# One decoder layer on one core: prompt attention in three batches, a convolution tile on ScalarE and GpSimd, value sums of four samples in one PSUM block

## What was changed

The prompt's attention runs in three batches: the first 128 query rows of all four heads, then the last 128 of heads 0 and 1, then of heads 2 and 3. Logits are made in place of the bias rows (`el`), which also take the turned probabilities; heads stand side by side in the value products. One of the three convolution tiles is multiplied on ScalarE (31 taps) and added on GpSimd (30 adds). The value sums of four samples are accumulated in one PSUM block, with probabilities laid out in zeroed rows (`smz`), and are copied and turned once. Several small operands of VectorE move to PSUM, and steps get new places.

```diff
-        SCORES_AT = {30.5: 0, 34: 1, 37.5: 2, 41: 3}
-        EXP_AT = {32: 0, 35: 1, 39: 2, 42: 3}
-        TURN_AT = {33.5: 0, 36.5: 1, 40.5: 2, 43.5: 3}
-        VALUES_AT = {35: 0, 38.5: 1, 42.5: 2}
-        NEW_AT, ROUTE_AT, TURN_SEL_AT, SPREAD_SEL_AT, TURN_MAX_AT, SPREAD_MAX_AT, EXPS_AT = 24, 26, 27, 28, 30, 31, 31
-        SUMS = ["m0", "m1", "m2", "m3", "m4", "m5", "d", "m6", "m7"]
-        SUMS_AT = {32: 0, 33.5: 1, 35.5: 2, 37: 3, 39: 4, 40.5: 5, 42: 6, 43: 7, 44: 8}
-        MEAN_CONV_AT, VAR_CONV_AT, DEN_AT = 41, 42.5, 43.5
+        SCORES_AT = {33: 0, 35: 1, 38.5: 2}
+        EXP_AT = {35: 0, 36: 1, 40: 2}
+        SCALE_AT = {35.5: 0, 37: 1, 40.5: 2}
+        TURN_AT = {36.5: 0, 40: 1, 41.5: 2}
+        VALUES_AT = {37.5: 0, 43: 1}
+        NEW_AT, ROUTE_AT, TURN_SEL_AT, SPREAD_SEL_AT, TURN_MAX_AT, SPREAD_MAX_AT, EXPS_AT = 24, 27, 29, 30, 33, 33.5, 34
+        SUM_AT = {34.5: 0, 35.5: 1, 37: 2, 38: 3, 39.5: 4, 40.5: 5, 42: 6, 44: 7}
+        DIL_AT = 43.5
+        MEAN_CONV_AT, VAR_CONV_AT, DEN_AT = 42.5, 43.5, 44
+        TAP_AT = {23 + k / 2: k for k in range(TAPS)}
+        ADD_AT = {26 + k: tuple(x for x in (2 * k, 2 * k + 1) if 0 < x < TAPS) for k in range((TAPS + 1) // 2)}
...
+            def add_tap(k):                                        # GpSimd
+                pool.wait_ge(tap_ready, k)
+                pool.wait_ge(conv_step[2], k)
+                pool.tensor_tensor(ca[:, 2, 0:SEQ], ca[:, 2, 0:SEQ], tap_buffer(k), ALU.add).then_inc(conv_step[2], 1)
...
+                if n == 0:                                         # TensorE, values_moba(n)
+                    pe.wait_ge(exp_done, 4)
+                elif n == 4:
+                    pe.wait_ge(vo_ready, 1)
...
-                    j = r % 4
-                    ins = pe.matmul(ps[j * DH:(j + 1) * DH, 7, 256:512],
-                                    smp[:, n * ROWS * MH + MH * r:n * ROWS * MH + MH * r + DH], vv[:, r],
-                                    start=r < 4, stop=r >= ROWS - 4, tile_position=(0, j * DH))
+                    j, at = r % 4, n % 4 * 256 + 16 * r
+                    ins = pe.matmul(ps[j * DH:j * DH + 16, 3, 256:512], smz[:, n // 4, at:at + 16], vv[:, r],
+                                    start=n % 4 == 0 and r < 4, stop=n % 4 == 3 and r >= ROWS - 4, tile_position=(0, j * DH))
...
-            def scores(h):
...
-                    pe.matmul(ps[:, 6, g * P:(g + 1) * P], qkv[r, U_DQ + g, 0:P], qkv[r, U_DK + g, 0:P],
-                              start=True, stop=True)
...
+            def scores(b):
+                if b == 0:
+                    pe.wait_ge(mc_ready, 2)
+                    pe.wait_ge(qn_done, len(QK))
+                elif b == 1:
+                    pe.wait_ge(l_read, 1)
+                else:
+                    pe.wait_ge(pt_evac, 4)
+                    pe.wait_ge(o_evac, 1)
+                w, qs = SUB[b], slice(P if b else 0, SEQ if b else P)
+                out = ps_l.rearrange("p (h g c) -> p h g c", g=4, c=w)
                 for g in range(NG):
+                    for k, h in enumerate(HEADS[b]):
+                        r = slice(h * DH, (h + 1) * DH)
+                        pe.matmul(out[:, k, g], qkv[r, U_DQ + g, qs], qkv[r, U_DK + g, 0:w], start=True, stop=True)
...
-                run(out[:, P:256], [(v[g][t], 3 + 2 * g + t) for g in range(NG) for t in range(2)])
...
+            def values_prompt(t):
+                for i, (g, k) in enumerate(steps):
+                    for h in range(HPG):
+                        pe.matmul(ps[h * DH:(h + 1) * DH, 4, 0:P], vnat[:, k, g * P + h * DH:g * P + (h + 1) * DH],
+                                  turned(h, g, k), start=i == 0, stop=i == len(steps) - 1, tile_position=(0, h * DH))
...
+            def tap(k):                                            # ScalarE
+                w = param[:, POFF["conv_w"][0] + 2 * TAPS + k:POFF["conv_w"][0] + 2 * TAPS + k + 1]
+                src = uext[:, 2, k:k + SEQ]
...
+                if k >= 4:
+                    sc.wait_ge(conv_step[2], k - 2)
+                sc.activation(tap_buffer(k), src, ACT.Copy, scale=w).then_inc(tap_ready, 1)
...
-                step(v.tensor_reduce(ca[:, :, SEQ:T], usx[:, :, :, :], AX.X, ALU.add))
+                taken = ps[:, 2, 0:KC * NS].rearrange("p (c n) -> p c n", c=KC)
+                step(v.tensor_reduce(taken, usx[:, :, :, :], AX.X, ALU.add))
...
-                v.tensor_tensor(ca[:, :, SEQ:T], ca[:, :, SEQ:T], b, ALU.add).then_inc(conv_done, 1)
+                v.tensor_tensor(ca[:, :, SEQ:T], taken, b, ALU.add).then_inc(conv_done, 1)
...
-            taps((2,), 0, 3)                                       # VectorE's order
             select_blocks()
-            taps((2,), 3, 6)
-            score_state(0, 3)
+            score_state(3, 6)
             selection_row()
-            score_state(3, NS)
+            taps(2, 3)
+            score_state(6, NS)
             cache_maxima()
```

More of the change, by code:

```diff
@@ L190, in build_layer @@
         vnat = sb("vnat", [P, 2, 640])
-        ebias_at = place[0]
-        ebias = sb("ebias", [P, 2, 4, 256])
-        oT = sb("oT", [P, 3, T])
[L194 to L199, removed]
+        el_at = place[0]
+        el = [sb(f"el{s}", [P, 2048]) for s in range(2)]
+        knat = sb("knat", [P, 2, 640], at=el_at)
+        scv = sb("scv", [NS * HALO // 2, 2, C], at=el_at + 2 * 640 * 4)
+        unat = sb("unat", [HALO, C], at=el_at + 2048 * 4)
+        snat = sb("snat", [NS, 1664], at=el_at + 2048 * 4 + C * 4)
+        oT = sb("oT", [P, 3, T])
         kv_at = place[0]
@@ L412, in taps_at, with tap_buffer, rows_of, sections @@
         def taps_at(c):
-            return ps[:, 3, 0:SEQ] if c == 2 else ps[:, 2, c * SEQ:(c + 1) * SEQ]
+            return ps[:, 2, c * SEQ:(c + 1) * SEQ]
+        def tap_buffer(k):
+            return rx[:, 0:SEQ] if k % 3 == 2 else squ[:, k % 3, 0:SEQ]
+        HEADS = [(0, 1, 2, 3), (0, 1), (2, 3)]
+        PARTS = [2 * sum(len(x) for x in HEADS[:b]) for b in range(4)]
+        SUB = [P, SEQ, SEQ]
+        def rows_of(b, tile):
+            return tile.rearrange("p (h c) -> p h c", c=4 * SUB[b])
+        def sections(b):
+            n, w = len(HEADS[b]), SUB[b]
+            for k in range(2 * n):
+                lo = k % n * 4 * w + k // n * 3 * w
+                yield k, el[b % 2][:, lo:lo + (w if k >= n else 3 * w)]
         def square(q):
@@ L426, in reversed_tiles, with load_bias @@
             return ap.rearrange("p (t c) -> p t c", c=P)[:, :, ::-1]
-        def load_bias(eng, h):
-            src = bass.AP(scratch.tensor, h * TW, [[1, P], [HPG * TW, 4], [1, 256]])
-            eng.dma_start(ebias[:, h % 2], src).then_inc(e_in[h % 2], 16)
+        def load_bias(eng, b):
+            w = SUB[b]
+            rows = el[b % 2][:, :].rearrange("p (h g c) -> p h g c", g=4, c=w)
+            for k, h in enumerate(HEADS[b]):
+                src = bass.AP(scratch.tensor, h * TW + SEQ - w, [[1, P], [HPG * TW, 4], [1, w]])
+                eng.dma_start(rows[:, k], src).then_inc(e_in[b % 2], 16)
         @block.sync
@@ L665, in gate_prompt @@
                 pool.tensor_tensor(uext[:, c, HALO:], ca[:, c, 0:SEQ], cb[:, c, 0:SEQ], ALU.mult).then_inc(u_ready, 1)
+            def add_tap(k):
+                pool.wait_ge(tap_ready, k)
+                pool.wait_ge(conv_step[2], k)
+                pool.tensor_tensor(ca[:, 2, 0:SEQ], ca[:, 2, 0:SEQ], tap_buffer(k), ALU.add).then_inc(conv_step[2], 1)
             for u in range(NU + KD):
                 low(u)
+                for k in ADD_AT.get(u, ()):
+                    add_tap(k)
                 if u == 0:
@@ L821, in new_logits @@
                 pe.wait_ge(new_ready, 2)
-                pe.matmul(ps[:, 7, 0:96], ones, rnd[:, :, :].rearrange("p a b -> p (a b)"), start=True, stop=True)
+                pe.wait_ge(nat_evac, N_U - 1)
+                pe.matmul(ps[:, 3, 256:352], ones, rnd[:, :, :].rearrange("p a b -> p (a b)"), start=True, stop=True)
                 for t in range(2):
-                    ins = pe.matmul(ps[:, 7, 96:128], ones, rnm[:, t].rearrange("p a b -> p (a b)"),
+                    ins = pe.matmul(ps[:, 3, 352:384], ones, rnm[:, t].rearrange("p a b -> p (a b)"),
                                     start=t == 0, stop=t == 1)
@@ L843, in turn_max @@
                 pe.wait_ge(mc_ready, 2)
-                pe.transpose(ps[0:64, 7, 200:328], mc[:, :], ident).then_inc(mc_turned, 1)
+                pe.transpose(ps[0:64, 3, 256:384], mc[:, :], ident).then_inc(mc_turned, 1)
             def spread_max():
                 pe.wait_ge(dg_ready, 1)
-                pe.matmul(ps[:, 7, 328:392], ones[0:64, :], dg[:, :], start=True, stop=True).then_inc(max_spread, 1)
+                pe.matmul(ps[:, 3, 384:448], ones[0:64, :], dg[:, :], start=True, stop=True).then_inc(max_spread, 1)
             def denominators():
@@ L856, in values_dilated @@
                 pe.wait_ge(sv_in, 16 * NG)
+                pe.wait_ge(padded, 2)
```

(158 more changed lines are left out.)

215 lines of the change are left out of this document (81 added, 134 removed).

## What the kernel has to compute

```python
h = rmsnorm(x, norm_mix_g);  z = h @ w_in          # 45 tiles of 128 columns, "units"
u = a * sigmoid(b)                                  # 384 channels
conv = layernorm(causal_depthwise_conv31(u) + b)    # 3 tiles of 128 channels
br_conv = silu(conv) @ w_conv_out
# 3 dilated groups x 4 heads x 32, group outputs added per head by softmax denominator
br_dil  = combine(softmax(q k / sqrt(32) + bias) v) @ w_dil_out
# 4 heads x 64; a sample attends to 3 chosen blocks of 256 of its 2048 cached positions
br_moba = (softmax(q k / 8 + bias) v) @ w_moba_out
x += (g0 * br_conv + g1 * br_dil + g2 * br_moba) @ w_out      # g = sigmoid(gates)
x += relu(rmsnorm(x) @ w_ff1)**2 @ w_ff2
```

## The kernel as it stood

| | before |
|---|---|
| median of 3 runs | 500.12 us |
| span of the profiled execution | 502.6 us |
| times of the three runs | 500.12, 499.56, 505.25 us |
| TensorE (PE) busy | 477.5 us, 95% |
| VectorE (DVE) busy | 332.3 us, 66% |
| ScalarE (ACT) busy | 231.1 us, 46% |
| GpSimd (POOL) busy | 156.1 us, 31% |
| chain that ended last | PE 77%, DVE 16%, issue 3%, ACT 2% |
| 130 to 150 us: PE, DVE busy; granted clock | 15.60, 14.56 us; 0.76 |
| 150 to 170 us: PE, DVE busy; granted clock | 19.45, 11.63 us; 0.72 |
| 190 to 211 us: PE, DVE busy; granted clock | 21.00, 11.16 us; 0.92 |

### Its profile

The page is one execution under the profiler, slowest core; times in us unless marked ns, Lnnn a source line. Parts: engine busy times, 40 slices in busy tenths (PEclk is TensorE's granted clock), DMA queues, the critical chain, the costliest instruction groups (busy, mean ns, idle before and its releaser), DMA issues.

```text
span 502.6 us, 9315 instructions
## 1 busy us (share of the span) xinstructions
PE 477.5 (95%) x3681; PEld 444.1 (88%) x3681; DVE 332.3 (66%) x473; ACT 231.1 (46%) x417; POOL 156.1 (31%) x101
## 2 busy tenths in 40 slices
PE   7999999997869899998979998999999999999997
PEld 5889989997767788887858898999999999999996
DVE  4239989999584994585328777877777764444440
ACT  6552645462123645363574266544544533433330
POOL 7585878688340537251023071000000000000000
PEclk9998999998775999897989999999999999999999
DMA  9999889979480886765391399888989999398900
GB/s 260 312 392 362 301 331 398 355 234 364 202 334 1 336 305 240 252 227 233 106 305 52 102 394 342 250 306 244 338 243 352 269 316 364 113 301 300 250 11 22
DMA packets 86124, 130.92 MB, mean 261 GB/s; under 512 B 2694, under 2 KB 81964, under 8 KB 83508
## 3 DMA queue, kind: packets, MB, share of 16 engines
q1 hardware_dynamic: 82333, 93.98, 58.5%
q0 software_dynamic: 3216, 35.99, 18.1%
q10 hardware_dynamic: 543, 0.51, 0.4%
HBM read 128.09 MB, written 24.74 MB: 304 GB/s over the span
## 4 chain that ended last, share of the span: by engine, by line
PE 77%; DVE 16%; issue 3%; ACT 2%; DMA 0%; ACTq 0%; DVEq 0%
PE ps L1056 37%; PE ps L742 15%; PE ps L747 8%; DVE kv L1460 3%; DVE ps L1492 2%; PE ps L873 2%; PE ps L978 2%; PE ps L948 2%; PE ps L717 1%; PE ps L973 1%; DVE sm L1464 1%; PE ps L925 1%; DVE ca L1505 1%; DVE sd L1533 1%; PE ps L935 1%
## 5 line engine op out<-in xcount | busy, mean ns | idle before, releaser
L643 POOL TENSOR_TENSOR rawlo<-raw,whi 128x1024 fp32r<-128x1024 f32 x48 | 114.4, 2393 | 75.6 <-ACT whi L1145 75.1
L742 PE MATMUL ps<-acts,whi 128*128 128x264 f32 x848 | 127.3, 307 | 0.9 <-DVE acts L1756 0.9
L742 PEld LDWEIGHTS ps<-acts,whi 128*128 128x128 f32 x848 | 118.1, 207 | 6.1 <-issue 3.5
L1775 DVE TENSOR_TENSOR ws<-fraw,ws 128x1024 fp32r<-128x1024 f32 x64 | 78.1, 1220 | 40.2 <-ACT ws L1340 40.1
L1056 PE MATMUL ps<-as,ws 128*128 128x264 f32 x768 | 94.7, 284 | 0.0
L1056 PEld LDWEIGHTS ps<-as,ws 128*128 128x128 f32 x768 | 93.3, 188 | 0.2
L1056 PE MATMUL ps<-hs,ws 128*128 128x264 f32 x768 | 93.1, 284 | 0.0
L1056 PEld LDWEIGHTS ps<-hs,ws 128*128 128x128 f32 x768 | 92.9, 188 | 0.1
L747 PE MATMUL ps<-acts,rawlo 128*128 128x264 f32 x384 | 58.7, 298 | 0.0
L1340 ACT CAST ws<-fraw 128x1024 fp32r<-128x1024 f32 x32 | 33.5, 1047 | 50.6 <-PE ps L1056 50.6
L747 PEld LDWEIGHTS ps<-acts,rawlo 128*128 128x128 f32 x384 | 52.4, 199 | 3.6 <-issue 3.1
(11 more groups left out here) (245 smaller groups left out, 501.6 us busy)
## 6 DMA issues: line engine op xcount, KB each, us to landing
fraw<-in_w_ff SPq DMA_DIRECT2D x32, 1024.0 KB, 8.6
raw<-in_w_in SPq DMA_DIRECT2D x14, 1536.0 KB, 11.6
out_dk_s<-in_state_dil_k SPq DMA_DIRECT2D x8, 1023.5 KB
out_dv_s<-in_state_dil_v SPq DMA_DIRECT2D x8, 1023.5 KB
ebias<-bias_rows SPq DMA_DIRECT2D x4, 512.0 KB, 8.6
out_dk_s<-in_state_dil_k SPq DMA_DIRECT2D x8, 255.5 KB
out_dv_s<-in_state_dil_v SPq DMA_DIRECT2D x8, 255.5 KB
raw<-in_w_in SPq DMA_DIRECT2D x3, 512.0 KB, 8.6
```

Of the source, the lines that this page charges most:

```text
L643: pool.tensor_tensor(raw_unit(u, True), raw_unit(u), whi[u % WR][:, :, :].bitcast(F32), ALU.subtract).then_inc(wlo_ready, 1)
L742: pe.matmul(out, whi[u % WR][:, k], acts[a][:, k], start=k + a == 0, stop=False)
L1775: v.tensor_tensor(ws[1][u % 4][:, :, :], (weights2 if second else weights1)(s, u % 2), ws[0][u % 4][:, :, :].bitcast(F32), ALU.subtract).t ...
```

## Timing with the edit

Change in run time: -3.9%.

| | before | after |
|---|---|---|
| median | 501.38 us (4 runs) | 480.49 us (4 runs, 479.24 to 484.45) |
| ratio, 95% interval | | 0.9614 (0.9545 to 0.9684) |
| span of the profiled execution | 502.6 us | 477.3 us |
| PE, DVE, ACT, POOL busy | 477.5, 332.3, 231.1, 156.1 us | 447.4, 317.0, 239.0, 178.7 us |

By the medians the kernel is 20.9 us faster. The ratio is taken over fast executions alone, so it is not the quotient of the two medians; by it the gain is some 19 us, from 16 to 23 us (estimate, from 0.0386 of 501.38 us). So what follows from comparing this profile with another can come out a few us larger than what the medians gained.

What follows compares the result with a forecast made beforehand. The prediction took TensorE to set most of the path from 170 us to the input projection's end. Gains of 7.5 + 2 + 2 + 3 = 14.5 us went with a forecast of 486 us, from 475 to 498.

Steps and rivals of the forecast that it cites:

- The value products: Prompt's value products on TensorE: four heads side by side on column groups take 4 us instead of 11.5, gaining 7.5 us.
- The turns: Turning the value sums back on TensorE, 0.34 us per block: nine blocks become three, gaining 2 us.
- The scores: Score products on TensorE: neighbours now read different rows; up to 5 of about 12 us could go, 2 us counted.
- The waits: TensorE's waits for VectorE, 4.4 us for maxima and 1.8 us for convolution mean: 3 us gained with taps gone from ahead.
- the taps and adds that wait for each other: Counted against the change: ScalarE and GpSimd get 31 taps and 30 adds, waiting between weight splits; no separate size given.
- The operand in PSUM: VectorE's 24-column add of 5.02 us now takes an operand from PSUM; VectorE called mostly off the chain; no separate gain.

## Afterwards

### Why the prediction was right in direction and range, and where it missed

I forecast 486 us, from 475 to 498 us; the kernel took 480.5 us, against 501.4 us before.

**Main cause.** Two things of like size made the kernel faster. Small VectorE steps no longer stand still behind GpSimd: with the two small sums sent through PSUM and nothing else changed, the kernel before took 488.5 us, 10.6 us less than the 499.1 us beside it. And TensorE has less to do, since small products on different rows or columns of the array now run side by side: with 12.1 us of products left out of the kernel before, close to what this saves, it took 489.8 us, 9.3 us less. In the changed kernel this second part does not show one by one: with the value products in order of heads again (3.4 us more of products) it took 479.8 us, with the scores in order of heads again (2.0 us more) 480.7 us, as waits shrank by as much. One block for four samples' sums gave about 2 us (482.6 us without it), which is not clear of the scatter. Against them, moving a convolution tile to ScalarE and GpSimd cost 7.2 us: with it back on VectorE the changed kernel took 473.3 us. Simply added, these four come to 14.8 us of the measured 20.9, two of them taken in the kernel before and two in the changed one. The other 6 us would be the batches, the new places in the order, and how the parts act together; no run separates them.

**The value products: right.** I forecast 7.5 us from putting four heads on four column groups, at the pace of the samples' sums. In TensorE's own time they went from 11.5 us to 0.79 + 0.61 + 1.45 + 1.02 = 3.9 us in the chain, 7.7 us less. The Trainium skill, "TensorEngine Tiling (Array Packing)", Overview, gives up to 4x where a dimension is at most 32. The trace agrees: 24 instructions took 2.88 us before and 0.79 us after, 3.6x.

**The turns: right.** Forecast 2 us; the trace has 0.44 us each from start to start, nine before and 1.5 us for all after, 2.5 us less.

**The scores: right in mechanism, a third of the size.** I counted 2 us, held back from "up to 5" because no row before showed that rows overlap as columns do. In the traces all score products went from 12.0 us at full clock to 5.8 us, 6.2 us less.

**The waits: wrong in sign, and the 3 us for a wrong reason.** I counted 3 us fewer of the 4.4 us for the maxima and the 1.8 us for the convolution mean, since taps go from ahead of the maxima. Both waits did go. But that for the maxima fell to 0.3 us in the kernel before with every tap in its place, once the small sums went through PSUM. And from the start of unit 24 to the branches TensorE's waits rose from 15.4 to 20.1 us: 4.2 us for the samples' exponentials, 2.9 us for logits whose bias rows landed late (their transfer could start only behind the value products of the batch before and took 13.7 us), 2.2 us for GpSimd's weight parts, 5.6 us at the branches against 3.0. Against my forecast I had named the taps and adds that wait for each other; they were real (7.2 us), only not strong enough.

**The step that failed: the clock was not in the sum.** The stretch of 20 us from 150 us had a granted clock of 0.72 before, and it stood in the table. I took every product at its own duration and asked only which are removed. The wait of 4.4 us ended at 145.5 us, and from 144 to 161 us the clock was granted at half, the lower level of 1.2 GHz, so that a unit of 3.0 us took 5.85 us. From unit 24 to the branches the half clock cost 17.1 us before and 4.5 us after. A wait that is taken away can also give back the slow products behind it: sending the small sums through PSUM took 4.4 us of waits from the kernel before, and the half clock cost 8.6 us less (one profile of each; the medians gained 10.6 us in all). The Trainium skill, "TensorE: Matmul & The Clock Gate", Part 1, says that the default is the throttled state and that activity releases it; the trace agrees in part: the clock from 140 to 165 us rose from 0.66 to 0.93 with that wait gone and every product kept, but in the kernel before it stayed at half until 161.2 us, although TensorE had no idle time from 145.5 us on.

**The operand in PSUM: named, and not understood.** I listed the 24-column add of 5.02 us and that one operand moves to PSUM, but called VectorE mostly off the chain, and did not ask why so small a step took so long. The add was on the chain, and so was its like on 32 columns: three steps took 4.44 us with two SBUF operands and 0.38 us with one in PSUM, GpSimd subtracting in both cases. The Trainium skill, "SBUF — State Buffer", Who interferes with whom, says that a VectorE instruction with two SBUF inputs contends with a GpSimd instruction that reads SBUF. The trace agrees: two of the three steps ended each with one of GpSimd's subtractions. It also shows more than one instruction's length: the add began 0.3 us ahead of two subtractions, while GpSimd was still issuing a gather, and ended only with the second, 5.02 us for what takes 0.18 us with an operand in PSUM.

So the median fell inside the range and the direction was right, by a sum of 14.5 us for 20.9 us that had one wrong sign, one term of a third of its size and no term for the clock. That it came so near is in part luck: in the profiles, products gave 16.3 us where I had 11.5, waits cost 4.7 us where I had them give 3, and the clock, where I had nothing, gave 12.6 us; the errors had different signs.

### What to carry to other kernels

Look for tiny VectorE steps with durations out of all proportion, above all where GpSimd works at the same time; send one operand through PSUM, and look whether the slow matmuls behind the wait belong to its price too. Products that use 32 or 64 rows or columns belong side by side on different parts of the array, but in a kernel that has waits behind them part of that gain turns into waits (12.1 us of products were worth 9.3 us in the kernel before; in the changed one 3.4 us were worth nothing). An idle engine is not free: a chain of small steps that two engines hand to each other between larger ones can delay what stands behind it on both; the whole move cost 7.2 us where it relieved an engine that had slack.

### What the runs showed of the hardware

- A VectorE add with two SBUF operands, 0.18 us long with one in PSUM, stood still through two GpSimd subtractions in a row (4.64 us together), though the profile has it start 0.3 us ahead of them, at the end of a gather's issue on GpSimd. Of three like steps beside another such pair two stood still through one subtraction each (2.09 and 2.33 us), and the one between them took 0.18 us.
- A step of VectorE on 8 columns with a single SBUF tensor as operand took 2.28 us beside a subtraction of 2.35 us in the changed kernel, and 0.16 us before.
- The granted clock fell to half with waits of 2.3 and 4.4 us in the kernel before and of 3.2 and 4.2 us in the changed one, but not with one of 2.9 us there that ended at 198 us; and it fell at 202.1 us in the kernel before with no wait ahead. What it does behind one wait is not a constant: behind 4.4 us it was at half for 17 us in the kernel before and for 13.7 us in the one with fewer products, behind 4.2 us in the changed kernel for 3.4 us.
- A product on 32 rows overlaps with its neighbour on other rows even where only the heads' borders meet: 12 products of 128 columns took 1.85 us from start to start in order of heads and 0.88 us in turn, where a row group's three took 0.77 us alone (four times that is 3.1 us).
